# The scan's gate products: fourteen gate blocks as seven pairs of seven half-size block products, their sums on VectorE

## The chip, the cores and the metric

One core of a Trainium2 chip runs the whole kernel. The metric is the time of one execution on the device in microseconds (us), as the median of several runs. The engines are called TensorE (PE in the profile, its weight loads PEld), VectorE (DVE), ScalarE (ACT), GpSimd (POOL) and SyncE (SP; here it only issues transfers). Each has its own instruction queue, and they meet through semaphores.

## The reference

One decoder step for 1024 prompt tokens and 32 sample tokens (1056 in all, model width 1024, float32): an input projection, two token mixers (attention, and an RWKV-7 recurrence), gates, an output projection, and a mixture of experts. What matters here:

```
xn = rmsnorm(x);  u = xn @ w_in            # its last 2048 columns are the two branch gates
g_a, g_b = split(sigmoid(u_gate), 2)
g = sigmoid(gl) @ g2                       # the output gain of the recurrence ("gain")
for each token:                            # the recurrence, per head
    S = S*d - (S@kk)*(kk*a) + v*k;  o = S @ r
o = groupnorm(o);  o_b = (o + bonus) * g
x = x + (g_a*(o_a @ p_a) + g_b*(o_b @ p_b)) @ w_o
```

The gate columns of `w_in` are 16 blocks of 128 columns. Two are made in the stage ahead; the other 14 are made in the scan stage, 14 x (1024 x 128) weights against 1056 tokens.

## The kernel before

The program runs five stages one after the other: `stage_fox` (attention), `stage_rwkv_front` (projections of the recurrence), `stage_rwkv_scan`, `stage_mix`, `stage_experts`. The change is in `stage_rwkv_scan`, with one transfer more in `stage_rwkv_front`.

The scan takes the 1024 prompt tokens in `NCH` = 16 chunks of 64. TensorE, ScalarE and VectorE pass a chunk round among them: products with the state, with the chunk's own tokens and with a small triangular inverse. Pass `c` of the loops (0 to 16) does the first half of chunk `c` and the second half of chunk `c - 1`. What orders it:

- **TensorE** (`tensor`, L1596 to L1632) runs, in pass `c`: `x_from_state(c-1)`, `tokens(c)`, `x_from_values`, `grams`, `u`, `grow`, `o_from_state`, `across(c)`, `o_from_tokens(c-1)`, then `fill(...)`, then `corner(c)` and `turn(c-1)`. `fill` takes the next matmuls of a list of gate work that has nothing to do with the chunk. `tokens(c+1)` waits for `t_upd`, VectorE's `update(c)`.
- **VectorE** (L1754 to L1768) runs `mask_grams(c)` (L1705 to L1707), `centre(c-1)`, `new_state(c-1)`, `normalise(c-1)`, then in some passes steps of `solve(1)`, then `update(c)` (L1714), then `add_gained(c-1)` (L1747).
- **The triangular inverses** come from `solve` (L1682): 30 steps of two dependent instructions each on small blocks (L1690, L1692), then a fill of the diagonal (L1694) and two turned copies (L1700). The second copy waits until the first, which lies in the same buffer, is stored (`turned_stored`). `solve(0)`, for chunks 0 to 7, runs ahead of the loop. `solve(1)` is spread by `SOLVE_STEPS` over passes 2 to 6: 8, 8, 8, 7 and 1 steps; a step is one turn of its generator, so the 31st holds the diagonal and the first copy and the 32nd the second copy. GpSimd loads and stores the blocks and then issues the ring loads (L1460) that `across` waits for; for chunk 7 that is behind the second copy of `solve(1)`.
- **The gate work** is the list `UNITS`: 42 units of a gate block by a third of the tokens (8 matmuls of 352 columns, each shown as two records, L1495) and 12 gain units of one matmul (L1488). They alternate between two PSUM banks `gate_p`; ScalarE copies each to one of three buffers (`keep_units`, L1645) and SyncE stores it (L1420). `FIRST_FILLS` puts 88 matmuls ahead of `across(0)` and 6 behind, `FILL` 16 into each of passes 1 to 15, `LAST_FILLS` 4 and 10 into pass 16. SyncE loads each block's weights (512 KB) two blocks ahead.

The start of the gate work of pass `c` (where `o_from_tokens` ends) is called the fill of pass `c` below.

Of the kernel before, what the change touches and what calls it, by code (L numbers as in the profile page):

```python
# [32 lines left out]
GATE_N, GATE_RING = NT // 3, 3  # L33
# [6 lines left out]
UNITS = []  # L40
for _c in range(2, NCH):
    if 4 <= _c < 10:
        UNITS.append(("gain", 2 * (_c - 4)))
    UNITS.append(("gate", 3 * _c))
    if 4 <= _c < 10:
        UNITS.append(("gain", 2 * (_c - 4) + 1))
    UNITS.extend([("gate", 3 * _c + 1), ("gate", 3 * _c + 2)])
UNIT_STEPS = list(accumulate({"gate": KD, "gain": 1}[_kind] for _kind, _ in UNITS))
FIRST_FILLS, FILL, LAST_FILLS = (88, 6), 16, (4, 10)
# [101 lines left out]
def build(nc, a, upto=99):  # L151

    with ExitStack() as ctx:
# [32 lines left out]
        e.xn_d = dram("xn_rows", (P, KD, NT))  # L186
# [836 lines left out]
def stage_rwkv_front(e):  # L1023
# [35 lines left out]
    with memory(e) as (sb, ps), nc.Block() as block:  # L1059
# [17 lines left out]
        def _(sp):  # L1077
# [13 lines left out]
            for n in range(3, len(ORDER) + GATES // 2):  # L1091
                sp.wait_ge(made, 2 * (n - 1))
# [29 lines left out]
            sp.wait_ge(stored, 32)  # L1122
# [228 lines left out]
def stage_rwkv_scan(e):  # L1351
# [9 lines left out]
             "gn_root gn_rec gn_out o_turned o_stored unit_made unit_kept").split()  # L1361
    q = {n: sem(f"scan_{n}") for n in names}
    w_loaded = [sem(f"gate_w_loaded{b}") for b in range(2)]
    gate_stored = [sem(f"gate_stored{s}") for s in range(GATE_RING)]
    g2_loaded = sem("scan_g2_loaded")
# [4 lines left out]
    with memory(e) as (sb, ps), nc.Block() as block:  # L1370
# [7 lines left out]
        gw = sb("gate_w", [P, 2, KD, P])  # L1378
# [4 lines left out]
        gate = e.u[:, 12, 0:GATE_RING * GATE_N].rearrange("p (s n) -> p s n", s=GATE_RING)  # L1383
# [20 lines left out]

        @block.sync
        def _(sp):
            for j in range(2, 4):
                sp.dma_start(gw[:, j % 2], a["w_in"][22 + j]).then_inc(w_loaded[j % 2], 16)
            sp.dma_start(g2w, a["g2"]).then_inc(g2_loaded, 16)
            last_gain = max(n for n, (kind, _) in enumerate(UNITS) if kind == "gain")  # L1410
            for n, (kind, x) in enumerate(UNITS):
                if n == len(UNITS) - 1:
                    sp.wait_ge(q["state_ready"], NCH + 1)
                    sp.dma_start(a["wkv_prompt"], state[:]).then_inc(stored, 16)
                sp.wait_ge(q["unit_kept"], n + 1)
                if n == last_gain:
                    sp.dma_start(e.mix_first, a["p_ab"][0, :, 0:HP]).then_inc(e.mix_first_loaded, 16)
                j, third = divmod(x, 3)
# [56 lines left out]
        def _(pe):  # L1475
            ident = e.c("ident")

            def units():


                for n, (kind, x) in enumerate(UNITS):
# [10 lines left out]
                    if third == 0:  # L1492
                        pe.wait_ge(w_loaded[j % 2], 16 * (j // 2))
# [1626 lines left out]
```

## Time and profile before

| | |
|---|---|
| median of 3 runs | 1702.08 us (1694.32 to 1703.6) |
| span, first to last instruction | 1650.8 us |
| rest of the median | 51.3 us |
| busy PE / DVE / ACT / POOL | 93% / 39% / 22% / 22% |
| stage_rwkv_scan | about 682 to 1010 us of the span |
| mean granted TensorE clock | 0.973 |

The profile is one execution, and it gives that execution's span alone: its own whole time is not recorded beside the three runs, so the span is set against their median. Each row of a view has a start or a window, and times in us unless marked ns. A timeline row reads: start, duration, engine, line of the kernel, operation, output <- inputs, shape, number of instructions merged into it, and in brackets how long the engine was idle before it and what ended that.

### The profile page before, as it was taken

What the parts mean: (1) busy time and instruction counts of PE and PEld (TensorE: products, weight loads), DVE (VectorE), ACT (ScalarE), POOL (GpSimd) and SP (SyncE); (2) the same over time, 40 slices, a digit from 0 to 9 for tenths busy, and PEclk for the clock granted to TensorE, in tenths of its full rate; (3) what the DMA queues carried; (4) which work ended last, traced back from release to release, by engine and by line L of the source; (5) the groups of instructions that cost most, each with busy time, mean ns of one, the idle gap of its engine ahead of it and who ended that gap; (6) DMA issues with size and microseconds to landing.
All of it is one profiled execution on the core that took longest, in us unless ns stands there. A gap on an engine that the chain in (4) does not pass through costs nothing. (4 is left out here: it accounts for less than half of the span.)

```text
span 1650.8 us, 29328 instructions
## 1 busy us (share of the span) xinstructions
PE 1533.3 (93%) x12183; PEld 895.8 (54%) x12183; DVE 648.2 (39%) x1348; ACT 364.8 (22%) x711; POOL 363.9 (22%) x417
## 2 busy tenths in 40 slices
PE   7999998989999999999999999999999399999992
PEld 4664454554878888667667765444554233333320
DVE  4203144433156458434633332345566322222225
ACT  3002144444122332012211111121112111111122
POOL 3001056654200000143242210001311331111123
PEclk9999999999999999999999999999999599999996
DMA  6603299999432211342231114443401789999996
GB/s 231 231 34 115 84 326 336 374 340 349 124 113 79 77 64 41 93 126 78 59 94 45 58 39 174 145 171 105 190 26 46 262 274 420 399 400 409 398 324 241
DMA packets 104438, 309.25 MB, mean 187 GB/s; under 512 B 29272, under 2 KB 39704, under 8 KB 93776
## 3 DMA queue, kind: packets, MB, share of 16 engines
q1 hardware_dynamic: 76928, 232.80, 38.5%
q0 software_dynamic: 26080, 70.26, 13.2%
q10 hardware_dynamic: 1296, 4.29, 0.7%
q8 instruction: 98, 1.61, 0.4%
q14 instruction: 36, 0.29, 0.1%
HBM read 259.02 MB, written 56.14 MB: 191 GB/s over the span
## 5 line engine op out<-in xcount | busy, mean ns | idle before, releaser
L1178 PE MATMUL rw_pp<-rows,rw_w 128*128 128x264 f32 x960 | 217.7, 387 | 0.0
L1495 PE MATMUL gate_p<-rows,gate_w 128*128 128x352 f32 x672 | 206.4, 463 | 0.4 <-DMA gate_w<-in_w_in 0.4
L1178 PEld LDWEIGHTS rw_pp<-rows,rw_w 128*128 128x128 f32 x960 | 181.6, 190 | 33.4 <-issue 2.8
L1495 PEld LDWEIGHTS gate_p<-rows,gate_w 128*128 128x128 f32 x672 | 125.4, 190 | 72.2 <-ACT u_rw L1645 5.2
L2318 PE MATMUL x_p<-wgu,rows 128*32 128x512 f32 (+1 forms) x640 | 123.6, 607 | 2.7 <-DMA wgu<-in_we_gu 1.4
L2318 PE MATMUL x_p<-late,rows 128*32 128x512 f32 (+1 forms) x640 | 122.6, 599 | 0.0
L1460 POOL DMA_DIRECT2D t_ring<-t_blocks x128 | 69.3, 549 | 138.7 <-DVE tt L1714 136.0
L458 POOL DMA_INDIRECT rows<-in_cache_kT,page_index x41 | 42.0, 1025 | 190.8 <-PE fox_b L514 102.4
L2336 ACT ACTIVATE rows<-h_p,vec 128x128 f32<-128x128 f32 x96 | 27.3, 367 | 245.1 <-PE h_p L2313 245.1
L2345 DVE SCALAR_TENSOR_TENSOR obT<-x_p,moe_ent,late 128x1024 f32<-128x1024 f32 x24 | 30.8, 1284 | 116.7 <-PE x_p L2330 116.7
L2295 POOL DMA_INDIRECT y<-obT,moe_ent x24 | 24.4, 1016 | 231.2 <-DVE obT L2345 203.3
L934 DVE CUSTOM_DVE_ANT_0 fox_work<-fox_a,fox_work 128x1024 f32<-128x1024 f32 (+7 forms) x64 | 47.1, 754 | 67.3 <-PE fox_a L614 50.1
L2318 PEld LDWEIGHTS x_p<-wgu,rows 128*32 128x32 f32 (+1 forms) x640 | 30.2, 116 | 70.4 <-issue 61.0
L2330 PE MATMUL x_p<-wd,moe_aT 128*32 128x512 f32 (+1 forms) x320 | 60.0, 602 | 3.0 <-DVE moe_aT L2960 3.0
L2330 PE MATMUL x_p<-late,moe_aT 128*32 128x512 f32 (+1 forms) x320 | 59.8, 600 | 0.5 <-DVE moe_aT L2960 0.5
L1437 POOL DMA_DIRECT2D t_blocks_sb<-l_blocks x8 | 6.4, 813 | 241.8 <-issue 241.8
L1881 PE MATMUL mix_b<-obT,mix_wb 128*128 128x512 f32 x128 | 55.9, 595 | 0.0
L1645 ACT COPY u_rw<-gate_p 128x352 f32<-128x352 f32 x52 | 23.5, 451 | 131.3 <-PE gate_p L1495 129.8
L798 ACT ACTIVATE fox_work<-fox_work 128x1024 f32<-128x1024 f32 (+7 forms) x64 | 49.4, 772 | 12.2 <-DVE fox_work L934 11.6
L1881 PE MATMUL mix_b<-rows,mix_wa 128*128 128x512 f32 x112 | 51.6, 615 | 0.0
L2318 PEld LDWEIGHTS x_p<-late,rows 128*32 128x32 f32 (+1 forms) x640 | 28.3, 114 | 35.2 <-issue 28.7
L1714 DVE TENSOR_TENSOR tt<-t_ring,scan_tok 128x256 f32<-128x256 f32 x16 | 6.7, 421 | 101.9 <-PE scan_tok L1509 101.9
(478 smaller groups left out, 2530.0 us busy)
## 6 DMA issues: line engine op xcount, KB each, us to landing
wgu<-in_we_gu SPq DMA_DIRECT2D x16, 2048.0 KB, 12.8
late<-in_we_gu SPq DMA_DIRECT2D x16, 2048.0 KB
wd<-in_we_down SPq DMA_DIRECT2D x16, 1024.0 KB, 19.3
late<-in_we_down SPq DMA_DIRECT2D x16, 1024.0 KB, 11.2
rows<-in_cache_kT SPq DMA_DIRECT2D x41, 256.0 KB, 7.5
gate_rows<-u_rw SPq DMA_DIRECT2D x54, 176.0 KB, 1.9
y<-const SPq DMA_DIRECT2D x9, 1024.0 KB, 6.3
rows<-in_cache_v SPq DMA_DIRECT2D x34, 256.0 KB, 7.2
```

What stands on the lines that cost most here:

```text
L458: return pool.indirect_dma_start(out=out, out_offset=None, in_=source, in_offset=bass.IndirectOffsetOnAxis(ap=index[:, column:column + 1], ...
L798: act.activation(prob[:, u % 2, s, 0:n], prob[:, u % 2, s, 0:n], ACT.Exp, scale=-1.0, bias=stat[:, u % 2, s, 0:1], accum_out=e.sums[:, at: ...
L934: dve.tensor_tensor_reduce(prob[:, u % 2, s, 0:n], score[s][:, 0:n], ckb[:, p % 2, s, 0:n], -0.125, 3.0e38, ALU.add, ALU.min, stat[:, u % ...
L1178: mm = pe.matmul(pp[u % 2][:, c, 0:QN], w[:, n % 2, k, :] if n else e.w_first[:, k, :], e.xnT[:, k, at:at + QN], start=(i == 0), stop=(i = ...
L1460: pool.dma_start(ring[at, r, kind, :, col], e.t_d[kind, x, b, :, c]).then_inc(t_loaded[r], 16)
L1495: mm = pe.matmul(out[:, 0:GATE_N], gw[:, j % 2, k, :], e.xnT[:, k, at], start=(k == 0), stop=(k == KD - 1))
L1881: mm = pe.matmul(banks[n % NBK][:], weights[:, k], src[:, k, at:at + HN], start=(k == 0), stop=(k == HP - 1))
L2295: pool.indirect_dma_start(out=e.y2_d, out_offset=bass.IndirectOffsetOnAxis(ap=row, axis=0), in_=src, in_offset=None, bounds_check=2 * NTT ...
L2318: mm = pe.matmul(gu[d][at:at + n, :], hT[:, d, k, at:at + n], wgu[u][:, k, :], start=(k == 0), stop=(k == KD - 1))
L2330: mm = pe.matmul(yp[at:at + n, c], aT[:, d, k, at:at + n], wd[u][:, k, c * 512:(c + 1) * 512], start=(k == 0), stop=(k == 1))
L2336: ins = eng.activation(hT[:, d, k, 0:n], turned_p[:, k, 0:n], ACT.Copy, scale=e.v("norm_ffn")[:, k:k + 1])
L2345: dve.scalar_tensor_tensor(y[0:n, u].rearrange("p (c d) -> p c d", c=2), yp[0:n], w, x[0:n, u].rearrange("p (c d) -> p c d", c=2), ALU.mul ...
```

## The change

Two gate blocks (256 output columns) by two token quarters of 264 (528 tokens) are now one *pair*. Its weights are split into `a11`, `a12`, `a21`, `a22` (block by half of the 1024 inputs, each 4 x 128 columns) and its tokens into `b11`, `b21`, `b22` and a fourth part. Seven products of half the inputs replace eight. There are 7 block pairs by 2 token halves, 14 pairs, 98 products, of 4 matmuls of 264 columns each; and 16 gain products of one matmul of 264 columns, all of them now first.

- **Sums of the weights**: four per pair (`first_sums` two, `next_sum`, `last_sum`), each 128 x 512, on VectorE.
- **Sums of the tokens**: `t1` to `t4`, four per token half, each 128 x 1056. The first four run ahead of `solve(0)`; the second four within pair 6. They overwrite token parts, and `e.oaT` (the attention result), which `stage_rwkv_front` now stores to DRAM and the scan loads back after pair 6, 2.1 MB each way.
- **Sums of the products**: VectorE adds six of the seven products of a pair from PSUM to four buffers (128 x 264; the one for `i == 5` is 128 x 528); ScalarE copies only the first (`i == 0`). A product may start when the one two before it is emptied.
- **Order**: `FIRST_FILLS` is 43 products ahead of `across(0)` and 2 behind, passes 1 to 15 have 4 (5 in passes 3, 6, 9, 12, 15), pass 16 has 1 and 3. On VectorE the adds and sums of products 16 to 29 come between the steps of `solve(0)`, and the rest within the passes: one ahead of `normalise`, the others between the steps of `solve(1)` ahead of `update`, the last behind `add_gained`. Products count from 0, the 16 gains included.
- Weights come in quarters of 256 KB, each issued when the sum or product that used its place is done.

```diff
-GATE_N, GATE_RING = NT // 3, 3
+GATE_N = NT // 4
-FIRST_FILLS, FILL, LAST_FILLS = (88, 6), 16, (4, 10)
+GAINS, PAIRS, NPROD = 4 * HP, KD - 1, 7
+PRODUCTS = GAINS + 2 * PAIRS * NPROD
+FIRST_FILLS, LAST_FILLS = (43, 2), (1, 3)
+FILLS = [sum(FIRST_FILLS)] + [4 + (c % 3 == 0) for c in range(1, NCH)] + [sum(LAST_FILLS)]
+FIRST_ADDS = [max(0, GAINS + int((x * 0.76 - 3.0) / 1.78)) if x > 5 else 0 for x in range(1, SUB)] + [30]
@@ stage_rwkv_front, sync
             for n in range(3, len(ORDER) + GATES // 2):
+                if n == 6:
+                    sp.wait_ge(divided, HP)
+                    sp.dma_start(e.oa_d, e.oaT).then_inc(stored, 16)
@@ stage_rwkv_scan, sync: weights, stores, oaT back
+            for n in range(GAINS, PRODUCTS):
+                sp.wait_ge(q["unit_made"], n + 1)
+                if pair + 1 < 2 * PAIRS:
+                    if i == 0:
+                        sp.wait_ge(w_summed, 4 * pair + 3)
+                        load_weights(pair + 1, "a22")
+                    if i == 2:
+                        sp.wait_ge(w_summed, 4 * pair + 4)
+                        load_weights(pair + 1, "a21")
+                    if i == 3:
+                        load_weights(pair + 1, "a11")
+                    if i == 4:
+                        load_weights(pair + 1, "a12")
+                if i in (2, 4, 5, 6):
+                    sp.wait_ge(q["unit_added"], ADDED[n])
+                    store_gate(row + x // 2, lo + x % 2, x)
+                if pair == PAIRS - 1 and i == NPROD - 1:
+                    sp.dma_start(e.oaT, e.oa_d).then_inc(oa_back, 16)
@@ tensor
+                for n in range(PRODUCTS):
+                    bank = gp[n % 2][:, 0:GATE_N]
+                    if n >= 2:
+                        emptied(pe, n - 2)
+                        name, moving = (("a11", b11), ("s2", t2), ("a12", b21), ("s1", t1), ("s2", b22), ("a21", t3), ("a22", t4))[i]
+                        for k in range(half_k):
+                            mm = pe.matmul(bank, weights_at(pair, name)[:, k], moving[g][:, k],
+                                           start=(k == 0), stop=(k == half_k - 1))
@@ vector: sums
+                    if pair == PAIRS - 1:
+                        if i == 0:
+                            dve.tensor_tensor(t3[1], b22[1], t1[1], ALU.subtract).then_inc(t_second, 1)
+                            dve.tensor_tensor(t1[1], t1[1], b11[1], ALU.subtract).then_inc(t_second, 1)
+                        if i == 2:
+                            dve.tensor_tensor(t2[1], b22[1], t1[1], ALU.subtract).then_inc(t_second, 1)
+                    if i == 1 and pair >= 0:
+                        last_sum(pair)
+                    if i == 5 and pair + 1 < 2 * PAIRS:
+                        first_sums(pair + 1)
+                    if i == 6 and pair + 1 < 2 * PAIRS:
+                        next_sum(pair + 1)
+                    if pair == PAIRS - 1 and i == 6:
+                        dve.tensor_tensor(t4[1], b21[1], t2[1], ALU.subtract).then_inc(t_second, 1)
@@ vector: order
-            for _ in solve(0):
-                pass
+            first, later = solve(0), solve(1)
+            for n in range(SUB - 1):
+                next(first)
+                adds_upto(FIRST_ADDS[n])
+            adds_upto(FIRST_ADDS[-1])
+            next(first)
             for c in range(NCH + 1):
...
                     new_state(m)
+                solves = SOLVE_STEPS.get(c, 0)
+                begun = FILLED[c - 1] if c else 0
+                if B:
+                    adds_upto(begun + 1)
                     normalise(m)
-                for _ in range(SOLVE_STEPS.get(c, 0)):
+                for x in range(2, FILLS[c]):
+                    for _ in range((solves + 2) // 3 if x > 2 else 0):
+                        if solves:
+                            next(later)
+                            solves -= 1
+                    adds_upto(begun + x)
+                for _ in range(solves):
                     next(later)
                 if A:
                     update(c, b)
                 if B:
                     add_gained(m)
+                adds_upto(FILLED[c])
```

## Rows read from the trace of the kernel before

**Rows 1.** Windows of the scan: stretch, length, busy per engine (x instructions), clock, DMA share, GB/s.

```profile
682.20:749.80 67.60, 66.72 (x524) 44.13 (x524) 24.53 (x71) 10.15 (x22) 29.37 (x47) 0.98 0.47 120
749.80:834.70 84.90, 81.67 (x1444) 58.35 (x1440) 47.76 (x142) 17.92 (x41) 23.00 (x40) 1.00 0.27 69
852.70:1002.40 149.70, 146.02 (x2507) 105.50 (x2504) 48.15 (x141) 26.11 (x61) 30.30 (x56) 1.00 0.16 48
```

**Rows 2.** Timeline, ScalarE's copies behind back-to-back matmuls of 264 and of 352 columns.

```profile
671.69 0.60 ACT L1259 COPY rw_t<-rw_pp 128x528 f32<-128x528 f32 x1 [8.74 <-PE rw_pp L1178]
678.81 0.60 ACT L1259 COPY rw_t<-rw_pp 128x528 f32<-128x528 f32 x1 [6.52 <-PE rw_pp L1178]
...
856.55 0.45 ACT L1645 COPY u_rw<-gate_p 128x352 f32<-128x352 f32 x1 [1.61 <-PE gate_p L1495]
861.28 0.45 ACT L1645 COPY u_rw<-gate_p 128x352 f32<-128x352 f32 x1 [4.28 <-PE gate_p L1495]
```

**Rows 3.** VectorE's groups by shape: busy us, mean ns, then idle before.

```profile
L1707 DVE TENSOR_TENSOR rt<-scan_grams,const 128x512 f32<-128x512 f32 x16 | 10.9, 681 | 0.0
L847 DVE TENSOR_TENSOR v_tok<-v_tok 128x1056 f32<-128x1056 f32 x7 | 8.8, 1263 | 3.6 <-ACT v_tok L764 3.4
```

**Rows 4.** Timeline, VectorE ahead of the loop: the first step, the two turned copies, the mask.

```profile
692.15 0.21 DVE L1690 TENSOR_TENSOR t_spare<-t_blocks_sb 128x30 f32<-128x30 f32 x1 [9.54 <-DMA t_blocks_sb<-l_blocks]
...
714.31 0.62 DVE L1700 COPY t_spare<-t_blocks_sb 128x512 f32<-128x512 f32 x1
...
726.18 0.61 DVE L1700 COPY t_spare<-t_blocks_sb 128x512 f32<-128x512 f32 x1 [11.25 <-DMA t_blocks<-t_spare]
726.70 0.42 DVE L1705 TENSOR_TENSOR ltm<-scan_grams,const 128x256 f32<-128x256 f32 x1
```

**Rows 5.** Timeline, TensorE: across(0), and the fill of pass 1.

```profile
738.91 0.68 PE L1509 MATMUL scan_tok<-t_ring,ltm 64*64 64x64 f32 x16
...
749.84 3.82 PE L1495 MATMUL gate_p<-rows,gate_w 128*128 128x352 f32 x12
```

**Rows 6.** Timeline, a weight load of the gate work behind a gain.

```profile
714.99 4.44 PEld L1495 LDWEIGHTS gate_p<-rows,gate_w 128*128 128x128 f32 x16 [0.51 <-ACT u_rw L1645]
```

**Rows 7.** DMA issues between 682 and 700 us: KB each, median us to landing.

```profile
gate_rows<-u_rw SPq DMA_DIRECT2D x2, 176.0 KB, 2.9
```

**Rows 8.** Timeline, pass 3: its fill, VectorE up to update(3), and the fill of pass 4.

```profile
782.89 0.86 PE L1488 MATMUL gate_p<-u_rw,ones 128*128 128x352 f32 x2
...
785.52 0.17 DVE L1738 RECIPROCAL gn_stat<-gn_stat 128x4 f32<-128x4 f32 x1
...
786.07 0.36 DVE L1690 TENSOR_TENSOR t_spare<-t_blocks_sb 128x198 f32<-128x198 f32 x1
...
793.57 0.42 DVE L1714 TENSOR_TENSOR tt<-t_ring,scan_tok 128x256 f32<-128x256 f32 x1 [0.69 <-PE scan_tok L1509]
...
799.40 6.18 PE L1495 MATMUL gate_p<-rows,gate_w 128*128 128x352 f32 x20
```

**Rows 9.** Timeline, the fills of passes 2 and 6.

```profile
766.60 3.82 PE L1495 MATMUL gate_p<-rows,gate_w 128*128 128x352 f32 x12
...
834.72 2.63 PE L1495 MATMUL gate_p<-rows,gate_w 128*128 128x352 f32 x8
```

**Rows 10.** Windows behind two idle stretches of TensorE; columns as in rows 1.

```profile
678.00:682.20 4.20, 0.77 (x4) 0.32 (x2) 0.00 (x0) 0.60 (x1) 0.00 (x0) 0.93 0.22 80
682.20:684.00 1.80, 1.74 (x57) 1.77 (x61) 0.27 (x1) 0.13 (x1) 0.88 (x1) 0.50 0.40 86
...
830.00:833.00 3.00, 0.80 (x35) 0.61 (x36) 1.35 (x3) 0.73 (x2) 0.00 (x0) 1.00 0.33 68
```

**Rows 11.** The page's DMA issues: KB each, median us to landing.

```profile
wgu<-in_we_gu SPq DMA_DIRECT2D x16, 2048.0 KB, 12.8
```

**Rows 12.** Timeline, SyncE's queue in the front stage.

```profile
475.85 0.53 SPq L1095 DMA_DIRECT2D y<-const  x1
489.70 0.33 SPq L1093 DMA_DIRECT2D rw_w<-in_w_in  x1
```

More of the change, by code:

```diff
@@ L1466, in _ @@
             store_blocks(0)
-            for c in range(NCH):
+            load_ring(0)
+            load_ring(1)
+            for c in range(RING_T, NCH):
                 if c == RING_T:
@@ L1502, in fill @@
+            steps = products()
             def fill(count):
@@ L1624, in _ @@
                 elif c < NCH:
-                    fill(FILL)
+                    fill(FILLS[c])
                 else:
@@ L1631, in _ @@
                     turn(m)
-            fill(UNIT_STEPS[-1])
+            fill(PRODUCTS)
         @block.scalar
@@ L1669, in _ @@
                 if A:
-                    keep_units(sum(FIRST_FILLS) + c * FILL)
-            for n in range(kept, len(UNITS)):
-                act.wait_ge(q["unit_made"], n + 1)
-                after(act, gate_stored[n % GATE_RING], 16 * (n // GATE_RING))
-                act.copy(gate[:, n % GATE_RING], gp[n % 2][:, 0:GATE_N]).then_inc(q["unit_kept"], 1)
+                    keep_units(FILLED[c])
+            keep_units(PRODUCTS)
         @block.vector
@@ new lines, in _, with adds @@
+            sum_steps = sums()
+            def adds():
+                for n in range(PRODUCTS):
+                    pair, i = divmod(n - GAINS, NPROD)
+                    if n >= GAINS and i:
+                        bank = gp[n % 2][:, 0:GATE_N]
+                        dve.wait_ge(q["unit_made"], n + 1)
+                        if i == 1:
+                            dve.wait_ge(q["unit_kept"], KEPT[n])
+                        else:
+                            dve.wait_ge(q["unit_added"], ADDED[n - 1])
+                        fresh = {1: 2, 3: 3, 4: 1}.get(i)
+                        if fresh:
+                            dve.wait_ge(gate_stored[fresh], 16 * (4 + pair))
+                        if i == 5:
+                            dve.tensor_tensor(gate[:, 2:4], gate[:, 2:4], bank.unsqueeze(1).to_broadcast([P, 2, GATE_N]),
+                                              ALU.add).then_inc(q["unit_added"], 1)
+                        else:
+                            to, of = {1: (2, 0), 2: (0, 0), 3: (3, 2), 4: (1, 3), 6: (2, 2)}[i]
+                            dve.tensor_tensor(gate[:, to], gate[:, of], bank, ALU.add).then_inc(q["unit_added"], 1)
+                    next(sum_steps)
+                    yield n + 1
@@ L1754, in _, with adds_upto @@
+            steps = adds()
+            added = 0
+            def adds_upto(count):
+                nonlocal added
+                while added < count:
+                    added = next(steps, PRODUCTS)
+            first, later = solve(0), solve(1)
[4 more added lines that the diff above has]
+            next(first)
             for c in range(NCH + 1):
```

184 lines of the change are left out of this document (122 added, 62 removed).

## The prediction

> **What bounds the kernel now.** The page gives TensorE 93% of the span and VectorE 39%; the windows say what that means in the scan. TensorE is busy 66.7 of 67.6 us ahead of pass 1, 81.7 of 84.9 in passes 1 to 5, 146.0 of 149.7 in passes 7 to 15 [rows 1]. So matmul time taken away is worth its full length wherever nothing else is nearly as late. VectorE's mean says little about that. In passes 1 to 5 it has 47.8 of 84.9 us, against 48.2 of 149.7 in passes 7 to 15, and in pass 3 it is idle 0.69 us in all between its last solve instruction and `update(3)` [rows 8]: there it is already as late as TensorE. Ahead of the loop it is a chain of its own: solving from 692.15, first turned copy 714.31, then 11.25 us on the store of that copy, second copy 726.18, and only then the chunk's mask at 726.70 [rows 4]. This stretch and passes 2 to 5 decide the sign.
>
> **The matmuls.** 32 matmul records of 264 columns take 7.12 us from copy to copy (678.81 less 671.69), 0.2225 each; a unit of 16 records of 352 columns takes 4.73 us [rows 2]. Before: 42 units, 198.7 us. After: 98 products of 8 records, 1.78 us each, 174.4 us. The gains keep their columns (12 x 352, 16 x 264). TensorE is relieved of 24.3 us. A pass had 32 records, 9.46 us; it gets 4 products, 7.12 (2.34 less), or 5, 8.90 (0.56 less).
>
> **VectorE's prices.** An instruction of 512 columns takes 0.68, one of 1056 takes 1.26 [rows 3], one of 256 takes 0.42 [rows 8]. Hence, along that line, 0.43 for an add of 264, 0.70 for the double one, 0.68 for a weight sum, 1.26 for a token sum. One that needs nothing from its forerunner starts 0.09 before that ends (726.18 + 0.61 against 726.70 [rows 4]); a dependent one pays some hundredths. That makes 0.36, 0.62, 0.65 and 1.22. A pair costs 5 x 0.36 + 0.62 + 4 x 0.65 = 5.0 us of VectorE, 14 pairs 70 us, the eight token sums 10.
>
> **Ahead of the loop.** The first four token sums (5.0 us) run in VectorE's 9.54 us wait for the blocks [rows 4] and cost nothing; without that wait they would cost 5. Up to the first turned copy the solving now holds the adds of products 17 to 22 and 24 to 26 (eight single, one double, 3.5 us) and eight weight sums (5.2), 8.8 in all. Products that VectorE reaches too early cost more: the gains run in a row, and each has to wait for a copy (0.51 us behind a gain before [rows 6]), and from the fifth on for a store, 2.9 us to landing [rows 7]; 16 gains take between 7.1 us (their matmuls) and some 14 (four rounds of four matmuls, a copy and a landing). I take 2 us for VectorE's waiting (bounds 0 and 4). First copy: 714.3 + 8.8 + 2 = 725.1. Then comes what no add can pass: VectorE's queue is in order, so it does the adds of products 27 to 29 and stands at the second copy, 11.87 us behind the first as before: 737.0. TensorE has two banks; ScalarE empties that of product 30 (an `i == 0`), so it gets through product 32 by about 734. Product 33 needs the add of 31, behind that copy (0.5), three mask instructions (0.34, 0.34, 0.6) and the add: 739.2. Products 33 to 42 are ten, 17.8 us: `across(0)` at 757.0, where it was 738.91; the ring is no limit (12.7 us behind the second copy before [rows 4, 5], so 749.8). From `across(0)` to the fill of pass 1 it is 10.9 us (749.84 less 738.91 [rows 5]), with 6 matmuls then and 2 products now, both 3.55. Fill of pass 1: 768 instead of 749.8, **+18** (bounds 16 and 20, from the 0 and 4).
>
> **Passes 2 to 5.** Ahead of `update` VectorE did, from the fill on, 3.18 us of centring, state and normalising, then the solving: 786.07 less 782.89 [rows 8]. From `update` to the next fill is a chain through TensorE, 5.83 us (799.40 less 793.57 [rows 8]). The solving of these four passes is the 30 steps and the first copy: 22.2 (714.31 less 692.15 [rows 4]) and 0.6. The new order puts into them, ahead of `update`, eight single and three double adds (4.7 us), nine weight sums (5.9) and, since pair 6 begins in pass 4, all four second token sums (4.9). Together 4 x 3.18 + 22.8 + 15.5 = 51.0, and 4 x 5.83 = 23.3 more: 74.3 us from the fill of pass 2 to that of pass 6, where it was 834.72 less 766.60, 68.1 [rows 9]. TensorE alone would have needed 68.1 - 3 x 2.34 - 0.56 = 60.5. So these passes become VectorE's, **+6.2**. Bounds: +4 if the adds overlap their neighbours better or the 2.2 us stall of TensorE at 830 to 833 [rows 10], which lies in the 68.1, goes; +10 if it stays on top and VectorE waits for loads.
>
> **The rest.** Pass 1, not VectorE's: -2.3. Pass 6: -0.6 by matmuls; but the second copy of `solve(1)` now meets `oaT`'s 2.1 MB coming back, a size that takes 12.8 us [rows 11], and the ring of chunk 7 stands 12.7 us behind that copy; I take +2.5 (0 to 5), so **+1.9**. Passes 7 to 15: VectorE has 48 of 150 us and the adds bring some 28, so six times 2.34 and three times 0.56, 15.7, come off; 0.6 returned where an add behind two sums (passes 10, 15) holds a bank: **-15.1**. Pass 16 has 14 matmuls fewer and 4 products, 8.3 against 7.1, -1.2, and ends with an add, a store and the state's store, which was ahead: +0.5. The store of `oaT` is issued right behind the transfer at 475.85 and has 13.3 us until the weight load at 489.70 [rows 12]: nothing.
>
> Sum: 18 - 2.3 + 6.2 + 1.9 - 15.1 - 0.7 = +8.0.
>
> **The clock.** Behind 3.4 us in which TensorE hardly worked (0.77 busy of 4.2) its granted clock was 0.50, half of 2.4 GHz, in the next 1.8 us; behind 2.2 us of idleness at 830 it stayed 1.00 [rows 10]. The new waits are some 5 us at product 33, 3 to 7 in passes 2 to 5. Each that drops the clock costs at least half of 1.8, 0.9. I take two of five, +2; bounds 0 and 6.
>
> The Trainium skill (TensorE: Matmul & The Clock Gate, Part 1) has the throttled state as the default, which activity releases; the row at 682.20 agrees. By that rule all five waits would be followed by a slow stretch (rival D).
>
> Total +10. The page's span is 1650.8, so the changed span would be about 1661; with the 51.3 us that the median of 1702.1 has beyond it: **1712**.
>
> **The rivals.** (A) *TensorE keeps the scan.* If adds and sums hide completely, the 24.3 us come off: 1678. For: the 93%, and passes 7 to 15. Against: the order of VectorE's queue at the second copy, and the 0.69 us in pass 3. (B) *Only the start loses.* The loop follows TensorE everywhere, VectorE's additions in passes 2 to 5 falling into waits that pass 3 does not show [rows 8]: +18 - 2.3 - 7.6 - 0.6 - 15.1 - 0.7, 8 us faster, 1694. For: VectorE is busy only 47.8 of 84.9 us in passes 1 to 5; against: its idle time lies behind `update`, not ahead of it. (C) *Transfers and clock.* The adds' waiting is worse because 256 KB loads, gate stores and `oaT` share the queues; pass 6 waits its 5 us, the start 20, passes 2 to 5 take +10 and the clock 6: +2 + 3.8 + 2.5 + 4 on the forecast, 1724. It decides once a weight quarter lands later than about three products (5.3 us) behind its issue. (D) *Every wait drops the clock.* Mechanism and places as forecast, but five slow stretches of 1.8 us at half speed, 4.5 instead of 2: +12.5, 1714.6. For: the 0.50 behind 3.4 us; against: the 1.00 behind 2.2, and that three of the five waits are hardly longer than the former.
>
> **How the numbers follow.** A change under 0.5% (8.5 us) can't be told from none here. The forecast, VectorE's order ahead of the loop and in passes 2 to 5, gets 0.45, and D, which differs from it in the clock alone, 0.15; their own range is 1704 to 1720. A 0.11; B 0.16; C 0.13. Faster by over 0.5% (below 1693.6): A and under half of B, 0.18. Within 0.5%: the rest of B and a third of the forecast and D, 0.30. Slower: 0.52. The range goes from 1689 (it leaves A out) to 1724.
>
> **What would show it.** The matmul step: products 1.78 us apart in passes 7 to 15, their fills some 14 or 16 us apart (nine periods in 149.7 us before [rows 1]). The start: the second turned copy near 737, TensorE idle about 5 us just ahead, `across(0)` near 757. Passes 2 to 5: `update` waiting for nothing, and `tokens` waiting for it, with the fill of pass 6 about 74 us behind that of pass 2; pass 4 the longest, near 20. Wrong it would be if TensorE stays busy over 95% between product 16 and `across(0)`, or if `update` still waits for TensorE in passes 3 and 4.

## The result and the profile after

| | before | changed |
|---|---|---|
| median | 1701.45 us (4 runs, 1694.32 to 1703.6) | 1720.32 us (4 runs, 1717.79 to 1722.49) |
| ratio | | 1.0131, 95% interval 1.0093 to 1.0169 |
| profiled execution | span 1650.8 us | 1717.79 us, span 1716.1 us |
| scan stage | 329.2 us | 349.1 us |

The change makes the kernel 1.3% slower, +18.9 us by the medians where +10 was forecast. The scan stage alone is 19.9 us longer. Below, times "behind the start" of the scan count from SyncE's first load of the stage: 682.2 in the trace of before, 720.57 in that of after.

Lines of the page of after: span, busy time, TensorE's clock in 40 slices, the instruction queue, and the groups of the gate products, the weight loads and the gate stores.

```profile
span 1716.1 us, 29997 instructions
PE 1540.9 (90%) x12303; PEld 937.8 (55%) x12303; DVE 729.4 (43%) x1496; ACT 352.0 (21%) x687; POOL 365.1 (21%) x417
PEclk9999998999999999999989999999999689999997
q8 instruction: 99, 1.62, 0.4%
...
L1565 PE MATMUL gate_p<-rows,gate_w 128*128 128x264 f32 x520 | 127.2, 397 | 8.9 <-DVE u_rw L1898 8.6
...
gate_w<-in_w_in SPq DMA_DIRECT2D x38, 256.0 KB, 2.9
gate_rows<-u_rw SPq DMA_DIRECT2D x72, 132.0 KB, 2.8
```

VectorE has 81 us more than before, and TensorE, with fewer columns, is still busy 1540.9 us. The windows of the scan resolve that; they answer [rows 1], with the same columns, and cover the start up to the fill of pass 1, passes 1 to 5, and passes 7 to 15 (up to the last fill, so with the first product of pass 16).

```profile
720.60:812.10 91.50, 77.78 (x601) 60.62 (x601) 51.82 (x118) 11.39 (x28) 29.75 (x47) 0.91 0.53 138
812.10:907.50 95.40, 77.72 (x1451) 67.73 (x1449) 67.06 (x176) 12.46 (x29) 23.05 (x40) 0.89 0.31 91
923.20:1057.80 134.60, 130.63 (x2530) 110.06 (x2529) 75.51 (x196) 20.16 (x49) 31.21 (x58) 1.00 0.25 71
```

Each stretch splits into TensorE's idle time (length less busy), its columns at full clock, and what is left, which is put down to half clock (the granted clock beside it shows how much there was of that).

- *Start*, +23.9 us (67.6 before). Idle 13.7 instead of 0.9: +12.8. The 29 products and 16 gains ahead of this point hold 29 x 1.78 + 7.1 = 58.7 us of matmuls where the 94 matmuls before held 94 x 0.591 = 55.6: +3.1. The rest of the busy time, +8.0, is the clock, 0.91 on the mean.
- *Passes 1 to 5*, +10.5 us (84.9 before). Idle 17.7 instead of 3.2: +14.5. Columns -9.9. Busy time fell by 3.9 only, so the clock (0.89) took 6.0.
- *Passes 7 to 15*, -15.1 us. Idle 4.0 instead of 3.7, clock 1.00. Here 148 matmuls (87.5 us) became 40 products (71.2 us), 16.3 us less, and all but about one of these come off.

Pass 6 is 2.3 us shorter (15.67), the tail behind the last fill 3.0 us longer (11.96 against 8.96).

The start, in timeline rows of after: VectorE's first solve step, ScalarE and TensorE at the gains, the add of product 17, the first turned copy, the second, product 33 with the slow matmuls behind it, and `across(0)`. They answer [rows 4] and [rows 5].

```profile
732.02 0.20 DVE L1765 TENSOR_TENSOR t_spare<-t_blocks_sb 128x30 f32<-128x30 f32 x1 [5.88 <-DMA t_blocks_sb<-l_blocks]
...
732.27 0.76 ACT L1716 COPY u_rw<-gate_p 128x264 f32<-128x264 f32 x2 [5.57 <-DMA gate_rows<-u_rw]
732.71 7.95 PE L1551 MATMUL gate_p<-u_rw,ones 128*128 128x264 f32 x20 [5.24 <-ACT u_rw L1716]
...
744.31 0.43 DVE L1898 TENSOR_TENSOR u_rw<-u_rw,gate_p 128x264 f32<-128x264 f32 x1 [4.38 <-PE gate_p L1565]
...
767.23 0.61 DVE L1775 COPY t_spare<-t_blocks_sb 128x512 f32<-128x512 f32 x1
...
778.26 0.59 DVE L1775 COPY t_spare<-t_blocks_sb 128x512 f32<-128x512 f32 x1 [5.44 <-DMA t_blocks<-t_spare]
...
780.51 6.47 PE L1565 MATMUL gate_p<-rows,gate_w 128*128 128x264 f32 x16 [3.67 <-DVE u_rw L1898]
...
801.14 0.68 PE L1578 MATMUL scan_tok<-t_ring,ltm 64*64 64x64 f32 x16
```

ScalarE can't empty a gain because the store of its buffer, issued behind 1 MB of weight loads, has not landed; TensorE stands 5.24 us, and the next ten gains (20 records) take 7.95 us instead of 4.45. VectorE solved ahead of product 17 and then stood 4.38 us for it. The first copy came 46.7 us behind the start of the scan (forecast 42.9), the second 11.0 later. TensorE stands 3.67 us at product 33, and the two products (16 records) behind it take 6.47 us, where two products at full clock need 3.83.

TensorE's waits in passes 2 and 3, then pass 4 and the fill of pass 5, timeline of TensorE and VectorE, which answer [rows 8]; behind them TensorE's wait in pass 5, and four windows of the clock (one of pass 2, one of pass 4, two of pass 5).

```profile
837.62 1.56 PE L1578 MATMUL scan_tok<-const,u_rw 64*64 64x64 f32 x48 [2.84 <-DVE tt L1789]
...
857.95 1.56 PE L1578 MATMUL scan_tok<-const,u_rw 64*64 64x64 f32 x48 [3.64 <-DVE tt L1789]
...
864.43 2.05 PE L1565 MATMUL gate_p<-rows,gate_w 128*128 128x264 f32 x8
...
879.09 0.42 DVE L1789 TENSOR_TENSOR tt<-t_ring,scan_tok 128x256 f32<-128x256 f32 x1
879.57 1.56 PE L1578 MATMUL scan_tok<-const,u_rw 64*64 64x64 f32 x48 [5.91 <-DVE tt L1789]
...
886.76 2.05 PE L1565 MATMUL gate_p<-rows 128*128 128x264 f32 x8
...
899.42 1.56 PE L1578 MATMUL scan_tok<-const,u_rw 64*64 64x64 f32 x48 [4.20 <-DVE tt L1789]
...
836.00:840.00 4.00, 2.38 (x70) 2.38 (x74) 3.16 (x10) 0.00 (x0) 1.85 (x4) 0.63 0.05 9
878.90:882.00 3.10, 2.44 (x72) 2.44 (x76) 1.68 (x7) 0.00 (x0) 1.91 (x4) 0.50 0.04 8
899.00:902.00 3.00, 2.58 (x74) 2.58 (x78) 1.14 (x6) 0.13 (x1) 3.00 (x5) 0.50 1.03 417
902.00:905.00 3.00, 3.00 (x80) 2.94 (x76) 0.54 (x2) 1.32 (x3) 2.41 (x4) 0.50 0.97 304
```

`update` no longer waits for anything, and `tokens` waits for `update`: 2.84, 3.64, 5.91 and 4.20 us in passes 2 to 5. From the fill to `update` VectorE takes 11.18, 13.44, 14.66 and 12.20 us (in pass 4: 879.09 less 864.43). From `update` to the next fill it is 6.88, 6.96, 7.67 and 8.53 us, where before it was 5.83. TensorE comes back from each of these waits at half its clock: the 48 records of `tokens` take 1.56 us behind every one of them, where they take 0.93 us at full clock.

### The profile page after: what moved, and what is told of

Its sections match the earlier page's. It is cut to its first block and busy times, and to the rows that moved or that the text cites. A ratio compares the mean times of both kernels' runs of the same rounds, so it can differ in the third digit from the quotient of the medians.

```text
span 1716.1 us, 29997 instructions
## 1 busy us (share of the span) xinstructions
PE 1540.9 (90%) x12303; PEld 937.8 (55%) x12303; DVE 729.4 (43%) x1496; ACT 352.0 (21%) x687; POOL 365.1 (21%) x417
## 3 DMA queue, kind: packets, MB, share of 16 engines
q8 instruction: 99, 1.62, 0.4%
## 5 line engine op out<-in xcount | busy, mean ns | idle before, releaser
L1565 PE MATMUL gate_p<-rows,gate_w 128*128 128x264 f32 x520 | 127.2, 397 | 8.9 <-DVE u_rw L1898 8.6
L1565 PEld LDWEIGHTS gate_p<-rows,gate_w 128*128 128x128 f32 x520 | 98.5, 193 | 30.3 <-DVE u_rw L1898 13.1
L1565 PE MATMUL gate_p<-rows 128*128 128x264 f32 x264 | 63.4, 388 | 0.8 <-DVE u_rw L1898 0.5
L660 PE MATMUL fox_b<-fox_work,v_tok 128*64 128x128 f32 x576 | 45.8, 298 | 18.4 <-DVE dec_probT L960 10.8
L660 PEld LDWEIGHTS fox_b<-fox_work,v_tok 128*64 128x64 f32 x576 | 35.7, 148 | 39.5 <-issue 39.4
L1565 PEld LDWEIGHTS gate_p<-rows 128*128 128x128 f32 x264 | 49.6, 190 | 10.2 <-DVE u_rw L1898 1.1
```

The lines of the kernel that those rows point to most:

```text
L660: mm = pe.matmul(op[half(s)], v_tok[:, k, (2 * p + s) * DH:(2 * p + s + 1) * DH], probT[:, s, k, :], start=(k == 0), stop=(k == t))
L1565: mm = pe.matmul(bank, weights_at(pair, name)[:, k], moving[g][:, k], start=(k == 0), stop=(k == half_k - 1))
```

## The experiments

Stage times are from each kernel's one profiled execution: "F1" is the fill of pass 1 behind the start of the scan (67.6 before, 91.5 after), "F1 to F6" passes 1 to 5 (84.9 before, 95.4 after). Two executions of before gave 329.2 and 327.3 us for the scan, so stage differences of 2 us or less are not told apart. A ratio is set against executions of the kernel before that ran beside it; the intervals of e1, e2, e3, e7 and e8 overlap that of the changed kernel (1.0093 to 1.0169), and those of e5, e6, e9, e10 and e11 overlap one another, so between these only the stage times speak, from one execution each.

**The kernel before, once more.**

> The kernel before, profiled once more, since the trace of before spans 1650.8 us and its three runs took 1694 to 1704, while the changed kernel's profiled execution took 1717.8 us for a span of 1716.1. Theory: what lies around a span is under 2 us, the earlier trace is a faster execution, and the difference of some 45 us lies ahead of the scan (the front stage begins at 412 us there and 449 in the changed kernel), so the scan is again 329 us long (682.2 to 1011.4). Rival: the scan itself was faster in that trace, and is 10 us or more longer here, so that the change lost less in it than the 19.9 us that the two traces show.

Measured: 1694.2 us with a span of 1692.4. Its span and a row of SyncE, where the second stage begins; below them the same row of the first trace.

```profile
span 1692.4 us, 29328 instructions
448.11 0.81 SPq L1079 DMA_DIRECT2D rw_w<-in_w_in  x2
...
411.92 0.81 SPq L1079 DMA_DIRECT2D rw_w<-in_w_in  x2
```

Less than 2 us lie around a span. The "51.3 us beyond the span" of the forecast were no such thing: the trace of before is an execution in which the attention stage was 36.2 us shorter. Its scan rows hold: F1 67.6 and F1 to F6 84.1 here. The forecast took 51.3 on both sides, so its difference of +10 does not hang on it. Why that stage was shorter is not known.

**One wait of the start moved (e1).** The adds ahead of the second copy go on to product 32.

```diff
-FIRST_ADDS = [...] + [30]
+FIRST_ADDS = [...] + [33]
```

> The adds of products 30 to 32 come ahead of the second turned copy of the first solving instead of behind it (one number in FIRST_ADDS). Theory (VectorE's order): VectorE idled 5.4 us there on a store, so the copy is not later than 0.5 us, TensorE no longer waits 3.7 us at product 33, its clock stays up, and the fill of pass 1 comes 4 to 5.5 us earlier: ratio to before about 1.010 instead of 1.013. Rival (the ring or the store sets across(0)): the copy is delayed as long as the adds take, and the time does not change by more than 1 us. Rival (the clock alone): TensorE's wait goes, and only its 1 to 2 us of half speed.

Measured: 1721.18 us, ratio 1.0112 (1.0052 to 1.0172); F1 88.9, scan 345.5. VectorE and TensorE around the second copy, timeline:

```profile
784.46 0.43 DVE L1898 TENSOR_TENSOR u_rw<-u_rw,gate_p 128x264 f32<-128x264 f32 x1 [5.95 <-DMA gate_rows<-u_rw]
784.94 5.31 PE L1565 MATMUL gate_p<-rows,gate_w 128*128 128x264 f32 x16 [2.43 <-DVE u_rw L1898]
785.75 0.60 DVE L1775 COPY t_spare<-t_blocks_sb 128x512 f32<-128x512 f32 x1
```

By F1 the gain was 2.6 us, not the 4 and more of the queue-order theory. The add of product 31 writes a buffer whose last store is under way beside the blocks' stores, and stands 5.95 us for it. The second copy itself came 1.6 us later, where at most 0.5 was expected. TensorE's wait fell from 3.67 to 2.43 us only: behind the wait for the copy lay another, for a store.

**Solving spread from pass 1 on (e2).**

```diff
-SOLVE_STEPS = {2: 8, 3: 8, 4: 8, 5: 7, 6: 1}
+SOLVE_STEPS = {1: 8, 2: 5, 3: 7, 4: 4, 5: 7, 6: 1}
```

> The 32 steps of the second solving are dealt out over passes 1 to 6 as 8, 5, 7, 4, 7, 1 instead of 0, 8, 8, 8, 7, 1 over passes 1 to 6. Theory (VectorE bounds passes 2 to 5): the 5.0 us of the first eight steps move into pass 1, where update waited for TensorE 2 us, and later steps move down, so the stretch from the fill of pass 1 to that of pass 6 shortens from 95.4 us by 3 to 6, more where a wait becomes too short to drop the clock. Rival (TensorE or transfers bound these passes): what leaves passes 2 to 4 comes back in pass 1, and the stretch changes by under 1 us.

Measured: 1715.77 us, ratio 1.0094 (1.0063 to 1.0125); F1 91.4, F1 to F6 89.8 instead of 95.4, scan 343.0. TensorE's waits for `update` in passes 1 to 5 are 1.82, 2.01, 2.71, 2.45 and 4.20 us, where they were 0, 2.84, 3.64, 5.91 and 4.20, and the chains behind them 6.34, 6.83, 5.83, 5.83 and 8.71 us. The start did not move, so the two losses are separate, and the one in the passes depends on how VectorE's work is spread.

**Weight loads between the stores (e3).** The four loads of pair 0 go behind the stores of gains 1, 3, 5 and 7.

```diff
-for name in ("a21", "a22", "a11", "a12"):
-    load_weights(0, name)
 for n in range(GAINS):
     sp.wait_ge(q["unit_kept"], KEPT[n])
     store_gate(2 * KD + n // 4, n % 4, n % 4)
+    if n in (1, 3, 5, 7):
+        load_weights(0, ("a11", "a21", "a22", "a12")[n // 2])
```

> The four weight loads of the first pair are issued between the stores of the first eight gains instead of ahead of all of them. Theory: the first gain stores landed late because 1 MB of weights was in the queue ahead; TensorE waited 5.2 us for a gate buffer, and ran the gains behind it at half clock. Both go: product 16 starts 5 to 8 us earlier, VectorE's 4.4 us wait for product 17 goes, and the fill of pass 1 comes 4 to 6 us earlier. Rival (VectorE's own work bounds the start, sums and adds among the solving): the fill of pass 1 comes under 1.5 us earlier, and TensorE's waits move to its banks. Rival (the small transfers of the blocks are what is slow): the stores land as late as before.

Measured: 1717.63 us, ratio 1.0095 (1.0068 to 1.0123); F1 88.1, scan 344.6. Timeline, VectorE's first solve step, TensorE at the gains, the add of product 17, and product 33:

```profile
725.26 0.20 DVE L1765 TENSOR_TENSOR t_spare<-t_blocks_sb 128x30 f32<-128x30 f32 x1 [1.40 <-DMA t_blocks_sb<-l_blocks]
725.95 1.16 PE L1551 MATMUL gate_p<-u_rw,ones 128*128 128x264 f32 x4 [1.00 <-ACT u_rw L1716]
728.40 5.99 PE L1551 MATMUL gate_p<-u_rw,ones 128*128 128x264 f32 x16 [1.29 <-ACT u_rw L1716]
...
738.27 0.43 DVE L1898 TENSOR_TENSOR u_rw<-u_rw,gate_p 128x264 f32<-128x264 f32 x1 [4.37 <-PE gate_p L1565]
...
775.75 5.51 PE L1565 MATMUL gate_p<-rows,gate_w 128*128 128x264 f32 x16 [4.95 <-DVE u_rw L1898]
```

The gains' waits of 5.24 us became 1.00 and 1.29, and the first copy came 3.8 us earlier (42.9, exactly where the forecast had it). VectorE's wait for product 17, which the theory had going, is 4.37 us still, because the blocks too landed earlier, and solving began 7.0 us behind the start instead of 11.45. Product 17 is what the first copy waits for in both kernels, and it came 3.8 us earlier. A part was returned: the wait at product 33 grew from 3.67 to 4.95 us, and F1 moved by 3.4. The order of the stage's first transfers is thus the cause of what the first copy was late.

**Adds of one column (e4)**, then **adds and sums of one column (e5)**. VectorE's 84 adds touch one column, in e5 also all weight sums and the second four token sums; every instruction, wait and transfer stays. The gate columns of 14 blocks are then unfinished.

```diff
-dve.tensor_tensor(gate[:, to], gate[:, of], bank, ALU.add)
+dve.tensor_tensor(gate[:, to, 0:1], gate[:, of, 0:1], bank[:, 0:1], ALU.add)
 # e5 also: at("a21") -> at("a21")[:, 0:1, 0:1], and so on
```

> The adds of the products take one column instead of 264 (or 528), with all waits kept; the gates are left unfinished. Theory (VectorE's time): an add costs about 0.16 us instead of 0.43, so the first turned copy comes some 2.5 us earlier, and the stretch from the fill of pass 1 to that of pass 6 shortens from 95.4 us by 4 (its 14 adds) and up to 2 more where a wait of TensorE stays short enough for its clock; ratio to before about 1.009. Rival (the adds' waits, not their length): under 1 us in all.

> The adds, the weight sums and the second four token sums take one column, with all waits kept; the gates are left unfinished. Theory (VectorE's time bounds the start and passes 2 to 5, and the clock falls in its wake): the first turned copy 6 us earlier, the fill of pass 1 about 7; from the fill of pass 1 to that of pass 6 some 14 less than 95.4; passes 7 to 15 as in the changed kernel; in all 20 us less than the changed kernel, ratio about 1.000, the rest of the 24.3 us being eaten by the gains' stores and by the wait at the second copy. Rival A (only the matmul count matters, and something else than VectorE holds the matmuls): no change in passes 2 to 5. Rival (the weights' loads hold them): the same.

Measured: e4 1712.58 us, ratio 1.0063 (1.0043 to 1.0083), scan 337.8, F1 85.9, F1 to F6 91.0. e5 1701.6 us, ratio 1.0000 (0.9983 to 1.0017), scan 329.8, F1 86.0, F1 to F6 81.5. Windows of e5 over the start and passes 1 to 5:

```profile
727.80:813.90 86.10, 76.03 (x601) 60.25 (x601) 34.74 (x118) 11.32 (x28) 29.71 (x47) 0.92 0.58 147
813.90:895.30 81.40, 72.26 (x1450) 62.01 (x1448) 51.01 (x176) 12.44 (x29) 22.99 (x40) 0.98 0.34 102
```

The widths of the adds cost 11.3 us of the scan and those of the sums 8.0. At the start the sums cost nothing once the adds are narrow (85.9 against 86.0); theirs lies in passes 1 to 5. Without either, the kernel is as fast as before and no faster: 24.3 us of matmuls are gone, and still nothing is won, as the start alone is 18.4 us longer. It holds 10.1 us of TensorE's idleness and 6.2 us of half clock (76.0 busy, less the 66.7 of before and the 3.1). That is not the length of the adds and sums. Of the 10.1 us, 5.05 stand at the gains, where ScalarE waits for a store, and 3.15 at product 33, behind VectorE's wait for the store of the first copy.

**Five products in each of passes 2 to 6 (e7).**

```diff
-FILLS = [...] + [4 + (c % 3 == 0) for c in range(1, NCH)] + [...]
+FILLS = [...] + [4 + (2 <= c <= 6) for c in range(1, NCH)] + [...]
```

> One edit on the changed kernel: the passes with five products are 2 to 6 instead of 3, 6, 9, 12 and 15. Theory (VectorE bounds passes 2 to 5, TensorE passes 7 to 15): three products move to where TensorE waits anyway; passes 7 to 15 get 5.3 us shorter, the others only longer by the adds and sums that come along, 2 us, less what shorter waits give back in clock: 3 to 5 us gained, ratio about 1.008. Rival (TensorE bounds all passes): what is taken at one end comes back at the other, within 1 us of the changed kernel.

Measured: 1714.46 us, ratio 1.0079 (1.0049 to 1.0110), scan 343.3; F1 to F7 112.1 (111.1 after), F7 to F15 113.7 (118.0 after). Passes 2 to 6, which wait for VectorE, take three products more, 5.3 us of matmuls, and are 1.0 us longer; the later passes are 4.3 us shorter.

**All of them (e6)**: e1, e3 and e7, the blocks of `solve(1)` loaded ahead of the first two rings, and `SOLVE_STEPS = {0: 8, 1: 3, 2: 4, 3: 5, 4: 5, 5: 6, 6: 1}`.

> Five edits on the changed kernel: adds of products 30 to 32 ahead of the second turned copy; the first pair's weight loads between the gains' stores; GpSimd loads the second blocks ahead of the first two rings, and 8 steps of the second solving run in pass 0, then 3, 4, 5, 5, 6, 1 in passes 1 to 6; the passes of five products are 2 to 6 instead of 3, 6, 9, 12, 15. Theory: fill of pass 1 about 5 us earlier; from it to the fill of pass 6 some 83 us instead of 95.4, with two products more; passes 7 to 15 5.3 us shorter. In all 20 us less than the changed kernel: ratio 0.998 to 1.003. Rival: the rings land late behind the blocks, or VectorE holds the banks in pass 0 while it solves, and the gain is under 10 us: ratio over 1.005.

Measured: 1702.97 us, ratio 1.0018 (0.9999 to 1.0038), scan 329.3, F1 86.5, F1 to F6 84.6, F6 to F7 19.0, F7 to F15 113.6. Of the 1.3% that the change lost, 1.1 are back. Passes 5 and 6 are the long ones left, 20.16 and 19.01 us, and in pass 5 TensorE stands without a releaser (idle, with nothing in the trace that ended the idleness), as it did in e7 and e5. One row of each timeline, e6, e7, e5:

```profile
892.75 0.38 PE L1617 MATMUL scan_out<-un,tokens 64*64 64x64 f32 x4 [2.87 <-issue]
...
902.05 0.38 PE L1618 MATMUL scan_out<-un,tokens 64*64 64x64 f32 x4 [2.31 <-issue]
...
893.78 0.62 PE L1578 MATMUL scan_tok<-t_ring,ltm 64*64 64x64 f32 x13 [2.49 <-issue]
```

**`oaT` back three pairs later (e8), and the same in the combined kernel (e9)**, which has two more edits: `LAST_FILLS` of (2, 2), and the state's store ahead of the last gate block's.

```diff
-if pair == PAIRS - 1 and i == NPROD - 1:
+if pair == PAIRS + 2 and i == NPROD - 1:
     sp.dma_start(e.oaT, e.oa_d)
```

> One edit on the changed kernel: the 2.1 MB of oaT come back three pairs later (behind pair 9, in pass 9 or 10, instead of in passes 5 and 6). Theory 1: what is left of the long passes 5 and 6 is that transfer. The chain from update to the next fill was 8.53 us in pass 5 against 6.88 to 7.67 in passes 2 to 4, and the ring of chunk 7 comes behind the transfer. Then the chain of pass 5 falls to 7 to 7.5 us, the fill of pass 7 comes 1.5 to 3 us earlier behind that of pass 1, and the median is 1.5 to 3 us below the changed kernel. Theory 2: the chain is long because TensorE waits there for VectorE and then runs at half clock, whatever is transferred. Then pass 5 keeps 8 us or more and the time is within 1 us of the changed kernel's 1720. Theory 3: the transfer costs wherever it stands (an idle stretch of TensorE that no releaser ends, 2 to 3 us, then half clock). Then pass 5 gets shorter and pass 9 or 10 longer by the same 1 to 3 us, and the time does not change.

> The combined version with two edits more: oaT comes back behind pair 9, and the tail takes two products ahead of u and two behind (instead of one and three), with the state stored ahead of the last gate block's store. The combined version had 20.16 and 19.01 us from fill to fill in passes 5 and 6, with a 2.87 us idle stretch of TensorE and half clock, and a tail 3 us longer than the kernel before. If the transfer is the cause of the first (theory 1), these two periods fall to 17 to 18.5 each; the tail gives 2 us. Then the median is 1696 to 1700, below the kernel before (ratio 0.997 to 1.000). If the transfer only moves its stretch (theory 3), only the tail is gained: 1700 to 1702, ratio 1.000 to 1.002.

Measured, e8: 1722.67 us, ratio 1.018 (1.0158 to 1.0202), scan 351.7; before stood at 1691.76 beside it. Pass 5's chain from `update` to the fill fell from 8.53 to 7.93 us, and F1 to F7 stayed (111.0 against 111.1), while pass 10 became 17.16 us instead of 14.70. Timeline of e8, SyncE's issue and the row of TensorE behind the idle stretch; and the instruction queue's line in the transfer view of 973.0 to 976.3:

```profile
968.35 0.43 SPq L1480 DMA_DIRECT2D rows<-oa_rows  x1
976.17 0.39 PE L1578 MATMUL scan_out<-ones,tt 64*64 64x64 f32 x7 [2.71 <-issue]
...
q8 instruction: 1, 0.02, 1.7%
```

The third theory holds by half. An idle stretch without a releaser now stands where the transfer is, and pass 10 is 2.5 us longer. But the changed kernel has no such stretch in pass 5 (0.27 us at most), so pass 5 gave back 0.6 us only, and the scan grew by 2.6. Nor does such a stretch need the transfer: the kernel before, which has no `oaT` to bring back, has one in pass 5 in both its traces, here in the first.

```profile
832.81 0.39 PE L1549 MATMUL scan_out<-un,tokens 64*64 64x64 f32 x11 [2.15 <-issue]
```

In e9 (1694.99 us, ratio 1.0013, 0.9993 to 1.0034; scan 327.1) the stretch in pass 5 is down from 2.87 to 0.76 us and the pass to 16.83 us instead of 20.16, and none came in passes 9 and 10, beside `oaT` issued at 944.12. The edits to the tail, from which 2 us were expected, missed: from the fill of pass 15 to the end of the stage it is 27.2 us instead of 25.6. Pass 6 kept its 19.29, which has another cause. Timeline and window of e9:

```profile
902.39 0.68 PE L1578 MATMUL scan_tok<-t_ring,ltm 64*64 64x64 f32 x16 [2.28 <-DMA t_ring<-t_blocks]
...
903.00:906.00 3.00, 3.00 (x39) 2.67 (x34) 1.19 (x3) 0.37 (x1) 0.99 (x2) 0.51 0.13 27
```

This is the ring of chunk 7, late behind the second copy of `solve(1)`; and 0.51 is its second half, the clock. e9 has the shortest scan of all versions of the change: as fast as the kernel before, and not faster.

**Solve first, add later (e10, e11).** e11 is e9 with product 17's add behind 17 solve steps instead of 9; e10 has that, `SOLVE_STEPS = {0: 12, 1: 5, 2: 4, 3: 4, 4: 6, 5: 1}`, and `oaT` back in four pieces.

```diff
-FIRST_ADDS = [max(0, GAINS + int((x * 0.76 - 3.0) / 1.78)) if x > 5 else 0 for x in range(1, SUB)] + [33]
+FIRST_ADDS = [0] * 5 + [GAINS] * 2 + [GAINS + 1] * 9 + [x + 1 for x in range(17, SUB)] + [33]
```

> The version before (e9) with three edits: ahead of the loop the add of product 17, which waited 4.91 us there for the store of a gain's buffer with the solving queued behind it, comes after 16 solve steps instead of eight; solve(1) is spread 12, 5, 4, 4, 6 and 1 over passes 0 to 5, so that its second copy lies in pass 5 and not in pass 6; oaT comes back in four pieces of 0.54 MB behind pairs 9 to 12. Theory: both late spots are VectorE's queue order. Then the first copy comes 4 to 5 us earlier (39 to 40 us behind the stage's start instead of 43.9), the fill of pass 1 3 to 4 us earlier, and passes 6 and 7, 19.29 and 15.59 us before, have no 2.28 us wait for the ring and come to 16 and 14 us: 7 us in all, of which 1 to 2 are given back in passes 1 to 4. Median 5 us below e9, ratio to the kernel before 0.997 to 0.999. Rival: the transfers are the limit (the stores of gates queued behind those of the blocks): the waits stay where they are, at product 17 and 31, and the stage is as long as in e9 (327.1 us), ratio 1.001.

> The version e9 with the first of those edits alone (product 17's add behind 16 solve steps). Theory of the queue order: first copy 4 to 5 us earlier, fill of pass 1 3 to 4 us earlier, the rest as in e9, ratio 0.998 to 1.000. Rival (transfers): first copy at most 2 us earlier, fill of pass 1 within 1 us of e9's 85.4, ratio 1.001.

Measured: e10 1701.13 us, ratio 1.0022 (1.0003 to 1.0042), scan 332.1, first copy 45.8, F1 87.0. e11 1704.18 us, ratio 1.0020 (0.9992 to 1.0048), scan 332.6, first copy 46.2, F1 87.7. Both theories of the start missed: the copy came 2 us later, not earlier. TensorE stood 1.19 us at product 19, ran from there to product 34 without a wait, and then, at product 35, timeline of e11:

```profile
779.20 6.70 PE L1565 MATMUL gate_p<-rows 128*128 128x264 f32 x16 [6.53 <-DVE u_rw L1898]
```

In e9 it had stood 0.91, 0.33, 2.30, 0.77 and 1.88 us at five places; now it stood 6.53 us at one of two, and behind that one two products took 6.70 us at half clock (3.83 in e9). The edit also put the adds of three products more, and their sums, ahead of the first copy (12 adds there instead of 9), so it does not test the place of product 17's add alone. In e10 the second half came out as told: no wait for the ring, passes 6 and 7 15.67 and 14.41 us instead of 19.29 and 15.59. But 3.7 of these 4.8 us came back in pass 5, 20.52 instead of 16.83, where VectorE stood at the second copy for the store of the first.

## Why the prediction was right, and by how much it was off

It was slower, as forecast, and inside the range; the size was half of the measured. The sum came as near as it did by some luck: three of its terms lie outside their own bounds (ahead of the loop, passes 2 to 5, the clock), and pass 6 missed by 4.2 us the other way. By its steps:

- *The matmuls, -24.3*: products are 1.78 us apart, and passes 7 to 15 lost 15.1 us, the number forecast; but that stretch holds the first product of pass 16 too, for which the forecast has another 0.6 off under pass 16.
- *VectorE's prices*: adds 0.424 and 0.701 us, sums 0.685, token sums 1.25 against 0.43, 0.70, 0.68 and 1.26. The first token sums cost nothing, as told.
- *Ahead of the loop, +18, bounds 16 and 20; measured +23.9.* The chain was right in kind, down to the place of the stall at product 33. The term for VectorE's waiting, 2 us with bounds 0 and 4, was mis-sized: it measured 5.9 (1.5 us by which the blocks of `solve(0)` landed later than before, and 4.38 at product 17), and the first copy was 3.8 us later than forecast. The pricing took the stores' landing as 2.9 us; behind 1 MB of weight loads ScalarE stood 5.57 us for one (e3 gives the 3.8 us back). Copy to copy was 0.8 us shorter than taken. And product 33 to `across(0)`, ten products priced at 17.8 us, took 20.6, at a granted clock of 0.50 from 780.5 to 784 us and 0.77 from 784 to 788, behind the wait.
- *Pass 1, -2.3; measured -2.9.*
- *Passes 2 to 5, +6.2, bounds 4 and 10; measured +13.4.* VectorE's part was right: 51.0 forecast, 51.5 measured, pass 4 the longest. The term that failed is 4 x 5.83 us from `update` to the fill: it measured 30.0 instead of 23.3, at half clock.
- *Pass 6, +1.9; measured -2.3.* The ring of chunk 7 was not late in this kernel: `across(7)` came 9.7 us behind the second copy and did not wait. In e9 TensorE was there 8.9 us behind it and stood 2.28 us, so the wait is real and appears once TensorE is early enough to meet it.
- *Pass 16, -0.7*; with passes 7 to 15 it measured -12.1 instead of -15.8: the adds behind `turn`, then the state's store, end the stage 3.0 us later.
- *The clock, +2, bounds 0 and 6: the term mis-sized most.* By the windows it is 8.0 us in the start and 6.0 in passes 1 to 5, 14 in all. Of these, 2.8 us of the start and the 6.0 of passes 1 to 5 are already in the terms above (the chains there are 6.7 us longer in all). The forecast took two of five waits, and 0.9 us for each. All five were followed by half clock and cost 2.8 us (product 33), 1.05, 1.13, 1.84 and 2.70 (passes 2 to 5, less 5.83 each; a part of the last is `oaT`'s, 0.6 by e8). A sixth, the 5.24 us at the gains, which the forecast did not have, was followed by 3.5 us more (7.95 less 4.45). Rival D had the mechanism, but its 4.5 us were worked out from the same 0.9 and are too little by a factor of three.

Rival C, transfers and clock with 1724, came nearest in the total, and this case bears out a part of it. The first four weight loads landed 5.9 us behind their issue and a gain's store 7.0, and the start and passes 2 to 5 took more than its 20 and 10 us; but its 5 us in pass 6 did not come, and over the whole page weight quarters landed in 2.9 us by the median. What made passes 2 to 5 long was in the main VectorE's work, as the forecast had it, and not its waiting for loads: without the length of adds and sums passes 1 to 5 are 13.9 us shorter (e5).

The Trainium skill (TensorE: Matmul & The Clock Gate, Part 1) has the engine throttled by default and released by activity. The trace agrees for the waits of 3.64, 5.91 and 4.20 us, in the changed kernel as in e1 and e3. Shorter ones went both ways: behind 2.84 us the chain took 6.88 us in the changed kernel, and behind 2.83 and 2.84 us 5.84 and 5.83 in e1 and e3; in e2, 6.83 behind 2.01 us and 5.83 behind 2.71.

Where the expected gain went, in one sum: 24.3 us of matmuls off; against them 27.3 us of new idleness in the start and passes 1 to 5 (12.8 and 14.5), 14.0 of half clock there, and 3.0 net in pass 6, the later passes and the tail. 44.3 less 24.3 is 20.0, and the scan grew 19.9.

## What to carry to other kernels

Work moved to an engine that is idle on the mean costs what its in-order queue is late at the points where others wait, so look there for semaphore waits on transfers: what stands behind such a wait is late by all of it. An edit that takes one wait away mostly shows the next one, so price a chain to its end before believing the gain. And price each new wait of TensorE of some 3 us or more twice, once for itself and once for the half clock behind it, which cost 1.1 to 2.8 us here. That several short waits are cheaper than one long one is suggested by e9 against e11, but not shown, as their order of adds differs too.

## What was not expected of the hardware

- TensorE stood 2.3 to 2.9 us with no releaser in e5, e6, e7 and e8, each time within 14 us behind the issue of the 2.1 MB transfer, with the transfer engines near full (0.97 of them in e8 from 973 to 976 us). In e9, with that transfer in passes 9 and 10, there was none beside it. But the kernel before stood 2.15 us (1.33 in its second trace) in pass 5 without any such transfer, within the same group of matmuls (`un,tokens`) as e6 and e7, and with a packet of the instruction queue between 829 and 831 us, where the stretch begins. In e5, e6 and e8 a packet of that queue falls into the stretch, in e7 it falls beside it. So that TensorE waits for its program at certain places, and longer behind bulk data, fits these rows, but is not shown; and e1, e3 and the changed kernel had the transfer in pass 5 and no stretch over 0.5 us in it. The page of after has 99 such packets with 1.62 MB, 16.4 KB each. The Trainium skill (Runtime: NRT & Kernel Launch, Terms) says that an engine's instruction memory is refilled in blocks of 16 KiB, with which this row agrees.
- A gate store lands in 2.8 us by the median, but in up to 7.0 us among the gains behind the weight loads, and in up to 6.4 us in e1 from 768 to 790 us: ScalarE stood 5.57 us for one, VectorE 5.95 (e1) and 5.41 us (e9).
- Two executions of the same program differed by 41.6 us of span, 36.2 of them in the attention stage, with the scan within 2 us.
